# Hybrid attention block on 8 cores: the forget gate's sums, the first gate step and two small pieces of VectorE's work stand elsewhere in the order

## Chip, cores and metric

One Trainium2 chip; the program runs on 8 cores at once. The metric is the device time of the slowest core in microseconds (us). The cores exchange nothing: each projects keys and values for all 2048 tokens and attends from its own 256 rows.

## What is computed

```python
def reference(x, c, w_in, w_out, rel_bias, ..., ln_g, ln_b):
    ada = silu(c) @ w_ada + b_ada
    shift, scale, gate = split(ada, 3)
    h = layernorm(x) * (1 + scale) + shift
    aq, ak, av, ag, bq, bk, bv, bg, bf = split(h @ w_in)
    ya = diff_attention(aq, ak, av, rel_bias, lam, ...)       # 4 heads, softmax 1 - lam * softmax 2
    log_f = log_sigmoid(bf + b_forget)                        # one value per token and B head
    # forgetting attention: 8 heads of 64, cf = cumsum(log_f) over the tokens
    #   logits = q k / 8 + cf[query] - cf[key], causal
    yb = forgetting_attention(bq, bk, bv, log_f)
    y = concat(ya * silu(ag), yb * silu(bg)) @ w_out
    return layernorm_affine(ALPHA * x + gate * y, ln_g, ln_b)
```

x is 2048 x 1024, everything float32. The sum cf over the tokens is what the kernel calls running sums.

## The kernel before

Nothing is scheduled by a program: each of five engines runs a list of instructions written out by hand, in that order, and semaphores alone tie them together. An instruction that waits holds up all that stand behind it on its engine.

**Start.** The 16 token tiles come in four chunks of 512 tokens. For a chunk VectorE takes statistics (`half_stats`: bn_stats; `statistics`: bn_aggr, L924), ScalarE the inverse deviation (L682, L684), VectorE one Newton step on it (`deviation`, L931 to L935, each step waiting for the last), and both normalize (L942, L776). TensorE then transposes (`transpose_x`, L1374) one of 8 columns of 128 of the chunk at a time, a tile t = 0 to 31, into one of three banks `st`. ScalarE writes the modulated values (`modulate`, L701), ScalarE or for t from 14 on VectorE the rounded top part `h_hi` (L705, L948), GpSimd the rest `h_lo` = modulated - `h_hi` (L623), and TensorE multiplies both with the first key weights (`key_products`, L1470 to L1472) and, four tiles at a time, forms the forget logits (`forget_logits`, L1485). In its list the transposes of tile t+3 stand ahead of the products of tile t. Weights are split into top and rest too: `w_hi` on ScalarE (L692), `w_lo` = `w_raw` - `w_hi` in two halves, `split_w_lo(b)` on VectorE (L961) or `split_lo(b)` on GpSimd (L616). Blocks are numbered K, Q, V, G for group 0, 1, ...: block 1 holds the query weights of group 0.

**Groups.** Eight groups of attention follow, kinds A (g = 0 to 3, one differential head) and B (g = 4 to 7, two forgetting heads). Of group g TensorE's list has: V projections with the 16 score products (`score`, L1531) between them, the transposes of V (`turn_v`, L1554), G; then K(g+1) chunk 0, `spread_sum(g)` (L1582, the softmax denominators), K(g+1) chunks 1 to 3 and Q(g+1) with the 16 products `values(g, t)` (L1569) between. A score product waits for a bank out of three: the one of three tiles earlier must have been copied by ScalarE (`s_out`, L752), which waits for VectorE's mask and maximum (`mask_and_max`, L1124, L1131).

VectorE's list of a group: `mask_and_max`, `subtract_max` (L1153), in group 0 `log_forget` (the log sigmoid, its last instruction is L1101 and raises `lf_ready`), `mix_maps` (L1196 to L1201, the two softmaxes made one), `silu_gate` (L1164 to L1168), `invert_denominator` (L1189), `split_w_lo` for the values of the next group (L961), and `finish_group` (L1183, L1185, which needs the last value product). In group 0 two more stand behind it: `decay_columns`, which turns the running sums into a decay column of each token tile (a memset, 15 additions of 128x8 at L1112, each waiting for the last, and L1113), and `add_gate(0)` (L1238), the first of 16 steps of a sum for the last gate, whose weights come through two tiles of `y_t`.

TensorE forms the running sums (`running_sums`, L1518 and L1519: two products of 128x128 with `log_f`) at the end of group 0, into one of the two `misc` banks, which are handed out in the order of the list `misc_uses`. `log_f` lies in a corner of `y_t`, which `add_gate(0)` overwrites. The columns of decay are first read in group 4.

Of the kernel before, what the change touches and what calls it, by code (L numbers as in the profile page):

```python
# [22 lines left out]
P = 128  # L23
# [86 lines left out]
def misc_uses():  # L110
    uses = [("ZT", 0, pair) for pair in range(NC // 2)]
    for g in range(GROUPS):
        uses.append(("VT", g, 0))
        if 1 <= g <= A_HEADS:
            uses.append(("SS", g - 1, 0))
        uses += [("T", g, 0), ("VT", g, 1), ("VT", g, 2), ("VT", g, 3)]
        if g in (2, 4):
            uses.append(("GC", (g - 2) // 2, 0))
        uses.append(("DN", g, 0))
        if g == 0:  # L120
            uses.append(("CS", 0, 0))
    return uses
# [47 lines left out]
def build(nc, x, x_own, columns, early_cols, w_blocks, w_out, rel_bias, w_ada, w_gate, ln_g, ln_b, consts,  # L170
          selectors, out, gate_scratch):
    ctx = ExitStack()
    with ctx:
# [118 lines left out]
        lf_ready = sem("lf_ready")  # L292
        cs_read = sem("cs_read")
# [197 lines left out]
        def misc_read(n):  # L491

            kind, a, b = MISC[n]
            return {"ZT": (z_ready, b + 1), "VT": (v_ready, NC * a + b + 1), "T": (max_read, a + 1), "CS": (cs_read, 1),
                    "SS": (ss_read, a + 1), "DN": (dn_read, a + 1),
                    "GC": (gate_cols, a + 1)}[kind]
# [406 lines left out]
        def _(dve):  # L903
# [124 lines left out]
            for n in range(2, 2 * TPC):  # L1028
                half_stats(2, n)
            for t in range(PAIRED - 2, PAIRED):  # L1030
                split_h(t)
            statistics(2)
# [25 lines left out]
            for t in range(PAIRED, NC * KT):  # L1058
# [13 lines left out]
                if ch == NC - 1 and k == 3:  # L1072
                    split_w_lo(1)
                if ch == 2 and k == KT - 1:
                    take_z(0)
            lambdas()
# [25 lines left out]

            def decay_columns():

                u = use("CS", 0)
                dve.wait_ge(misc_done, u + 1)
                inner = misc[u % 2][:, 0:P].rearrange("p (t h) -> p t h", h=B_HEADS)
                total = misc[u % 2][:, P:2 * P].rearrange("p (t h) -> p t h", h=B_HEADS)
                before = rms_inv[:, 0:P].rearrange("p (t h) -> p t h", h=B_HEADS)
                link(dve.memset(before[:, 0, :], 0.0))  # L1110
                for t in range(1, NTT):
                    link(dve.tensor_tensor(before[:, t, :], before[:, t - 1, :], total[:, t - 1, :], ALU.add))  # L1112
                dve.scalar_tensor_tensor(decay[:, :, :], inner, -1.0, before, ALU.mult, ALU.subtract).then_inc(cs_read, 1)  # L1113
                dve.wait_ge(cs_read, 1)
# [114 lines left out]
            def add_gate(n):  # L1229
# [3 lines left out]
                if n:  # L1233
                    dve.wait_ge(gate_acc, n)
                if k:
# [12 lines left out]
            for g in range(GROUPS - 1):  # L1248
# [23 lines left out]
                if step:  # L1272
                    add_gate(step + 2)
                if kinds[g] == "A":
# [6 lines left out]
                if kinds[g] == "A":  # L1281
                    invert_denominator(g)
                if step:
                    add_gate(step + 4)
                if kinds[g] == "A":
                    split_w_lo(block_of("V", g + 1))
                finish_group(g)
                if kinds[g] == "B":
                    split_w_lo(block_of("V", g + 1))
                if g == 0:  # L1290
                    decay_columns()
                    add_gate(0)

# [71 lines left out]
        def _(pe):  # L1365
# [147 lines left out]
            def running_sums():  # L1513

                dst = take_misc(use("CS", 0))
                pe.wait_ge(lf_ready, 1)
                flat = log_f.rearrange("p t h -> p (t h)")
                pe.matmul(dst[:, 0:P], upto, flat, start=True, stop=True)  # L1518
                pe.matmul(dst[:, P:2 * P], ones[:, :], flat, start=True, stop=True).then_inc(misc_done, 1)  # L1519
# [37 lines left out]
            def values(g, t):  # L1557

                if t == 0:

                    pe.wait_ge(sub_done, NTT * (g + 1))
                if kinds[g] == "A":
# [44 lines left out]
            for g in range(GROUPS - 1):  # L1607
# [21 lines left out]
                if kinds[g] == "A":  # L1629
                    project("K", g + 1, 0)  # L1630
                    spread_sum(g)
                    project("K", g + 1, 1)
# [12 lines left out]
                if g == 0:  # L1645
                    running_sums()
# [93 lines left out]
```

## Time and profile before

| | |
|---|---|
| three runs, slowest core | 644.91 us median (644.88 to 646.22) |
| the profiled execution | 647.79 us |
| its span, core 0, the slowest | 646.0 us (the eight: 641.4 to 646.0) |
| TensorE matmuls, busy | 602.1 us, 93% of the span |
| VectorE / ScalarE / GpSimd, busy | 406.7 / 254.6 / 192.9 us |
| mean granted TensorE clock, core 0 | 0.985 of full speed |

The span goes from the first to the last instruction of a core, and the profiled execution's own time has another 1.8 us around it. Times below are in us from the span's start on core 0.

### The profile page before, as it was taken

To read this page: it belongs to the slowest core of one execution; us is meant where nothing else is said; L and a number is where in the kernel's file an instruction comes from. 1 tells how busy PE (TensorE), PEld (TensorE's weight loads), DVE (VectorE), ACT (ScalarE), POOL (GpSimd) and SP (SyncE) were. 2 spreads that over 40 slices of the span, in tenths; PEclk is the share of its full clock that TensorE was granted. 3 is DMA by queue.
4 is the path that set the end of the run, shared out by engine and by line. 5 is a ranking of instruction groups with operands and counts; after the bars stand their busy time and mean duration, and the time that the engine had idled before them with its cause. 6 is when DMAs were issued, how large, how long until landed. Compare 5 with 4: busy or idle time off the path is not lost.

```text
span 646.0 us, 9226 instructions; the slowest of 8 cores (641.4 to 646.0 us)
## 1 busy us (share of the span) xinstructions
PE 602.1 (93%) x3226; PEld 482.4 (75%) x3226; DVE 406.7 (63%) x963; ACT 254.6 (39%) x582; POOL 192.9 (30%) x206
## 2 busy tenths in 40 slices
PE   0579799999999999999999999999999999999994
PEld 0166466888788887888788878887888788878783
DVE  3787865479567865686668766715561556145867
ACT  1476763361145114421443145404550445047600
POOL 0147373071015401450126002700180018005910
PEclk9969999999999999999999999999999999999998
DMA  7999202020201111020203010202020102004801
GB/s 216 325 302 279 71 2 65 1 83 1 72 10 61 55 37 62 21 95 17 83 17 98 17 66 1 66 1 66 1 66 1 65 2 66 1 32 156 269 1 65
DMA packets 22862, 47.07 MB, mean 73 GB/s; under 512 B 2336, under 2 KB 6688, under 8 KB 22816
## 3 DMA queue, kind: packets, MB, share of 16 engines
q1 hardware_dynamic: 22816, 46.48, 22.8%
q8 instruction: 26, 0.43, 0.3%
q14 instruction: 20, 0.16, 0.1%
HBM read 45.42 MB, written 1.05 MB: 72 GB/s over the span
## 4 chain that ended last, share of the span: by engine, by line
PE 86%; DVE 4%; DMA 3%; POOL 2%; issue 1%; ACT 1%; SPq 1%; DVEq 0%; POOLq 0%; ACTq 0%
PE proj L1441 20%; PE proj L1443 19%; PE proj L1442 19%; PE st L1531 9%; DMA w_ada_sb<-in_w_ada 3%; PE po L1569 3%; PE misc L1554 2%; PE po L1575 2%; PE st L1374 1%; PE po L1547 1%; POOL h_lo L623 1%; PE misc L1485 1%; POOL acc_den L653 1%; PE proj L1470 1%; SPq L512 1%
## 5 line engine op out<-in xcount | busy, mean ns | idle before, releaser
L1441 PE MATMUL proj<-h_hi,w_hi 128*128 128x512 f32 (+1 forms) x608 | 265.8, 437 | 0.0
L1442 PE MATMUL proj<-h_lo,w_hi 128*128 128x512 f32 (+1 forms) x608 | 225.2, 370 | 0.0
L1443 PE MATMUL proj<-h_hi,w_lo 128*128 128x512 f32 (+1 forms) x608 | 225.0, 370 | 0.0
L1441 PEld LDWEIGHTS proj<-h_hi,w_hi 128*128 128x128 f32 x608 | 115.0, 189 | 22.8 <-issue 8.5
L1442 PEld LDWEIGHTS proj<-h_lo,w_hi 128*128 128x128 f32 x608 | 115.3, 190 | 20.8 <-issue 7.3
L1443 PEld LDWEIGHTS proj<-h_hi,w_lo 128*128 128x128 f32 x608 | 114.7, 189 | 20.3
L616 POOL TENSOR_TENSOR w_lo<-w_raw,w_hi 128x512 fp32r<-128x512 f32 x32 | 40.5, 1288 | 276.4 <-ACT w_hi L692 251.8
L653 POOL TENSOR_TENSOR acc_den<-scores,acc_den 128x448 f32<-128x448 f32 (+6 forms) x104 | 83.5, 803 | 15.2 <-POOL acc_den L653 0.4
L1531 PE MATMUL st<-q_pad,k_t 128*128 128x512 f32 (+15 forms) x256 | 81.1, 399 | 1.4 <-ACT scores L752 1.4
L714 ACT ACTIVATE k_t<-proj 128x512 f32<-128x512 f32 x32 | 19.1, 596 | 140.8 <-PE proj L1443 136.8
L761 ACT ACTIVATE scores<-scores 128x512 f32<-128x512 f32 (+15 forms) x128 | 44.8, 421 | 39.9 <-DVE scores L1153 38.9
L961 DVE TENSOR_TENSOR w_lo<-w_raw,w_hi 128x512 fp32r<-128x512 f32 x32 | 26.6, 873 | 52.4 <-ACT w_hi L692 52.4
L1153 DVE TENSOR_TENSOR scores<-scores,po 128x512 f32<-128x512 f32 (+15 forms) x128 | 46.5, 431 | 20.0 <-PE po L1547 17.3
L1124 DVE TENSOR_TENSOR st<-st,table 128x32 f32<-128x32 f32 (+1 forms) x128 | 27.5, 215 | 49.9 <-PE st L1531 49.7
L1531 PEld LDWEIGHTS st<-q_pad,k_t 128*128 128x128 f32 x256 | 47.5, 189 | 13.0 <-ACT scores L752 1.9
L756 ACT ACTIVATE scores<-st,decay 128x256 f32<-128x256 f32 (+15 forms) x128 | 40.4, 372 | 27.0 <-DVE acc_max L1138 20.6
L752 ACT ACTIVATE scores<-st 128x512 f32<-128x512 f32 (+7 forms) x64 | 25.2, 398 | 44.9 <-DVE acc_max L1131 44.9
L1138 DVE SCALAR_TENSOR_TENSOR acc_max<-st,decay,acc_max 128x240 f32<-128x240 f32 (+14 forms) x120 | 36.6, 346 | 2.3 <-DVE st L1124 0.2
L692 ACT ACTIVATE w_hi<-w_raw 128x512 fp32r<-128x512 f32 x64 | 36.7, 624 | 0.4 <-DMA w_raw<-in_w_blocks 0.2
L1374 PE MATMUL st<-consts_sb,early_hi 128*128 128x128 f32 x64 | 11.7, 324 | 21.4 <-ACT early_hi L776 19.4
L644 POOL COPY acc_den<-scores 128x32 f32<-128x32 f32 x8 | 1.7, 214 | 92.5 <-ACT scores L761 92.5
L1131 DVE TENSOR_TENSOR acc_max<-st,acc_max 128x480 f32<-128x480 f32 (+14 forms) x60 | 25.5, 425 | 5.8 <-DVE st L1124 0.4
(203 smaller groups left out, 784.8 us busy)
## 6 DMA issues: line engine op xcount, KB each, us to landing
w_raw<-in_w_blocks SPq DMA_DIRECT2D x32, 512.0 KB, 4.0
w_ada_sb<-in_w_ada SPq DMA_DIRECT2D x32, 256.0 KB, 12.6
early_hi<-in_x SPq DMA_DIRECT2D x8, 512.0 KB, 11.7
y_t<-in_w_gate SPq DMA_DIRECT2D x16, 256.0 KB, 3.0
late_lo<-in_x SPq DMA_DIRECT2D x4, 512.0 KB, 9.0
late_hi<-in_w_out SPq DMA_DIRECT2D x4, 512.0 KB, 6.5
late_lo<-in_w_out SPq DMA_DIRECT2D x4, 512.0 KB, 7.2
y_t<-in_x SPq DMA_DIRECT2D x2, 512.0 KB, 12.2
```

The costliest lines, as they stand in the source:

```text
L616: pool.tensor_tensor(w_lo[:, b % 3, ks], w_raw[:, b % 3, ks], w_hi[:, hi_slot(b), ks].bitcast(F32), ALU.subtract).then_inc(w_ready_p, 1)
L653: pool.tensor_tensor(part, score_tile(t), part, ALU.add).then_inc(den_step, 1)
L692: act.activation(w_hi[:, hi_slot(b), w_part(part)], w_raw[:, b % 3, w_part(part)], ACT.Copy).then_inc(w_hi_done, 1)
L756: act.activation(dst[:, m, :], src[:, m, :], ACT.Identity, bias=decay[:, t, head:head + 1]).then_inc(s_out, 1)
L761: act.activation(score_tile(t), score_tile(t), ACT.Exp).then_inc(prob_ready, 1)
L1124: dve.tensor_tensor(part[:, :, 0:width], part[:, :, 0:width], extra, ALU.add).then_inc(near_added, 1)
L1138: ins = dve.scalar_tensor_tensor(far[:, m, :], part[:, m, :], col, far[:, m, :], ALU.add, ALU.max)
L1153: dve.tensor_tensor(score_tile(t), score_tile(t), by_map(po)[:, :, OWN * t:NQ], ALU.subtract).then_inc(sub_done, 1)
L1441: pe.matmul(out_ap, w_hi[:, hi_slot(b), k, :], hi, start=(k == 0), stop=False)
L1442: pe.matmul(out_ap, w_hi[:, hi_slot(b), k, :], lo, start=False, stop=False)
L1443: ins = pe.matmul(out_ap, w_lo[:, b % 3, k, :], hi, start=False, stop=(k == KT - 1))
L1531: pe.matmul(by_map(st[n % 3], t), k_t[:, t * P:(t + 1) * P], q_pad[:, :, OWN * t:NQ], start=True, stop=True).then_inc(s_done, 1)
```

## The change

- `running_sums` moves up on TensorE, behind `spread_sum(0)`, and writes to the bank `po` in place of a `misc` bank. It now waits for the last `subtract_max` of group 0 and for `lf_ready`, and raises a new semaphore `sums_done`. The use "CS" goes from the list of `misc` uses.
- VectorE copies the sums from `po` to SBUF (`take_running_sums`, a new instruction) ahead of `mix_maps(0)`; every first value product of a group waits for that copy too (`cs_read`).
- `decay_columns` reads that copy and stands ahead of `finish_group(0)`; `add_gate(0)` stands ahead of `split_w_lo` of group 1's values, and waits for `sums_done`.
- `split_w_lo(1)`, the rest of group 0's query weights, moves from the middle of the fourth chunk (behind tile 27 of 31) to behind its last tile.
- `statistics(2)` moves ahead of the two `h_hi` of tiles 14 and 15.

```diff
-        if g == 0:
-            uses.append(("CS", 0, 0))
...
             for n in range(2, 2 * TPC):
                 half_stats(2, n)
+            statistics(2)
             for t in range(PAIRED - 2, PAIRED):
                 split_h(t)
-            statistics(2)
             deviation(2)
...
-                if ch == NC - 1 and k == 3:
-                    split_w_lo(1)
                 if ch == 2 and k == KT - 1:
                     take_z(0)
+            split_w_lo(1)
             lambdas()
...
+            def take_running_sums():
+
+                dve.wait_ge(sums_done, 1)
+                dve.tensor_copy(rms_inv, po[:, 0:2 * P]).then_inc(cs_read, 1)
+
             def decay_columns():
 
-                u = use("CS", 0)
-                dve.wait_ge(misc_done, u + 1)
-                inner = misc[u % 2][:, 0:P].rearrange("p (t h) -> p t h", h=B_HEADS)
-                total = misc[u % 2][:, P:2 * P].rearrange("p (t h) -> p t h", h=B_HEADS)
-                before = rms_inv[:, 0:P].rearrange("p (t h) -> p t h", h=B_HEADS)
+                dve.wait_ge(cs_read, 1)
+                inner = rms_inv[:, 0:P].rearrange("p (t h) -> p t h", h=B_HEADS)
+                total = rms_inv[:, P:2 * P].rearrange("p (t h) -> p t h", h=B_HEADS)
+                before = inv[:, 0:P].rearrange("p (t h) -> p t h", h=B_HEADS)
...
+                if g == 0:
+                    take_running_sums()
                 if kinds[g] == "A":
                     mix_maps(g)
                 silu_gate(g)
...
                 if kinds[g] == "A":
                     invert_denominator(g)
+                if g == 0:
+                    add_gate(0)
...
                 if kinds[g] == "A":
                     split_w_lo(block_of("V", g + 1))
+                if g == 0:
+                    decay_columns()
                 finish_group(g)
                 if kinds[g] == "B":
                     split_w_lo(block_of("V", g + 1))
-                if g == 0:
-                    decay_columns()
-                    add_gate(0)
...
             def running_sums():
 
-                dst = take_misc(use("CS", 0))
+                pe.wait_ge(sub_done, NTT)
                 pe.wait_ge(lf_ready, 1)
                 flat = log_f.rearrange("p t h -> p (t h)")
-                pe.matmul(dst[:, 0:P], upto, flat, start=True, stop=True)
-                pe.matmul(dst[:, P:2 * P], ones[:, :], flat, start=True, stop=True).then_inc(misc_done, 1)
+                pe.matmul(po[:, 0:P], upto, flat, start=True, stop=True)
+                pe.matmul(po[:, P:2 * P], ones[:, :], flat, start=True, stop=True).then_inc(sums_done, 1)
...
                     pe.wait_ge(sub_done, NTT * (g + 1))
+                    pe.wait_ge(cs_read, 1)
...
                     project("K", g + 1, 0)
                     spread_sum(g)
+                    if g == 0:
+                        running_sums()
```

On VectorE, at the end of group 0, the program of before has this order (`work` holds the denominators, the squares and the sums; the last row is the first of group 1):

```order
L1189 RECIPROCAL work<-misc 128x256
L961 TENSOR_TENSOR w_lo<-w_raw,w_hi 128x512 x2
L1183 TENSOR_TENSOR work<-po,work 128x256
L1185 TENSOR_TENSOR work<-work 128x256
L1110 MEMSET work 128x8
L1112 TENSOR_TENSOR work<-work,misc 128x8 x15
L1113 SCALAR_TENSOR_TENSOR decay<-misc,work 128x128
L1238 TENSOR_SCALAR y_t<-y_t,silu_c 128x512
L1124 TENSOR_TENSOR st<-st,table 128x2x32
```

and the changed one, from the same place on VectorE, this one:

```order
L1190 RECIPROCAL work<-misc 128x256
L1241 TENSOR_SCALAR y_t<-y_t,silu_c 128x512
L960 TENSOR_TENSOR w_lo<-w_raw,w_hi 128x512 x2
L1112 MEMSET work 128x8
L1114 TENSOR_TENSOR work<-work 128x8 x15
L1115 SCALAR_TENSOR_TENSOR decay<-work 128x128
L1184 TENSOR_TENSOR work<-po,work 128x256
L1186 TENSOR_TENSOR work<-work 128x256
L1125 TENSOR_TENSOR st<-st,table 128x2x32
```

The gate step and the 17 instructions of the decay now stand ahead of the two that need the last value product, and nothing stands between these two and the first mask of group 1.

On TensorE the changed program has this behind the first chunk of K(1), where before only the first row and the projection stood:

```order
L1588 MATMUL misc<-acc_den,ones 128x512
L1523 MATMUL po<-y_t,consts_sb 128x128
L1524 MATMUL po<-y_t,ones 128x128
L1446 MATMUL proj<-h_hi,w_hi 128x512
L1447 MATMUL proj<-h_lo,w_hi 128x512
```

The two products of the running sums went there from between the last value product of group 0 and the first score product of group 1.

On VectorE, in the fourth chunk of the start, before:

```order
L1055 TENSOR_REDUCE y_t<-misc 128x32 x2
L948 TENSOR_SCALAR h_hi<-st,scale,shift 128x512 x4
L961 TENSOR_TENSOR w_lo<-w_raw,w_hi 128x512 x2
L948 TENSOR_SCALAR h_hi<-st,scale,shift 128x512 x4
L977 TENSOR_SCALAR norm_col<-columns_sb 128x1
L979 TENSOR_TENSOR neg_lam<-lam_sum 128x1
```

and now:

```order
L1054 TENSOR_REDUCE y_t<-misc 128x32 x2
L947 TENSOR_SCALAR h_hi<-st,scale,shift 128x512 x8
L960 TENSOR_TENSOR w_lo<-w_raw,w_hi 128x512 x2
L976 TENSOR_SCALAR norm_col<-columns_sb 128x1
L978 TENSOR_TENSOR neg_lam<-lam_sum 128x1
```

The eight `h_hi` of the chunk now follow each other, and the two halves of the query weights' rest come behind the eighth.

## Rows read from the trace of the kernel before

**Rows 1.** The page, part 4: the chain that ended last, by engine.

```profile
PE 86%; DVE 4%; DMA 3%; POOL 2%; issue 1%; ACT 1%; SPq 1%; DVEq 0%; POOLq 0%; ACTq 0%
```

**Rows 2.** TensorE's waits from 100 to 180: total, times, longest, us.

```profile
PE st L1531 <- ACT scores L752: 1.4, 1, 1.4
```

**Rows 3.** Timeline of TensorE, groups 1 and 2: start, duration, [idle before <-releaser].

```profile
171.16 0.47 PE L1518 MATMUL misc<-y_t,consts_sb 128*128 128x128 f32 x2
...
171.68 1.02 PE L1531 MATMUL st<-q_pad,k_t 128*128 128x512 f32 x2
...
177.79 0.97 PE L1531 MATMUL st<-q_pad,k_t 128*128 128x416 f32 x2 [1.45 <-ACT scores L752]
...
192.19 0.60 PE L1554 MATMUL misc<-consts_sb,v_t 128*128 128x128 f32 x4
...
240.02 1.10 PE L1531 MATMUL st<-q_pad,k_t 128*128 128x512 f32 x2
...
258.91 0.60 PE L1554 MATMUL misc<-consts_sb,v_t 128*128 128x128 f32 x4
```

**Rows 4.** Timeline of VectorE from the end of group 0.

```profile
171.41 0.42 DVE L1183 TENSOR_TENSOR work<-po,work 128x256 f32<-128x256 f32 x1 [4.50 <-PE po L1569]
...
172.36 2.92 DVE L1112 TENSOR_TENSOR work<-work,misc 128x8 f32<-128x8 f32 x15
...
175.64 0.49 DVE L1238 TENSOR_SCALAR y_t<-y_t,silu_c 128x512 f32<-128x512 f32 x1
```

**Rows 5.** Timeline of VectorE and TensorE in the middle of group 0.

```profile
145.86 1.25 DVE L1101 SCALAR_TENSOR_TENSOR y_t<-work 128x128 f32<-128x128 f32 x1
147.37 1.76 DVE L1196 RECIPROCAL work<-misc 128x256 f32<-128x256 f32 x1 [0.26 <-PE misc L1582]
...
150.15 0.42 DVE L1201 TENSOR_TENSOR scores<-scores 128x256 f32<-128x256 f32 x1
...
153.34 0.59 PE L1569 MATMUL po<-scores,v 128*128 128x256 f32 x2
...
161.38 1.76 DVE L1189 RECIPROCAL work<-misc 128x256 f32<-128x256 f32 x1
165.62 1.29 DVE L961 TENSOR_TENSOR w_lo<-w_raw,w_hi 128x512 fp32r<-128x512 f32 x2 [2.48 <-ACT w_hi L692]
```

**Rows 6.** Timeline of VectorE, GpSimd and TensorE, fourth chunk, tiles 27 to 31.

```profile
91.36 2.37 DVE L961 TENSOR_TENSOR w_lo<-w_raw,w_hi 128x512 fp32r<-128x512 f32 x2
91.53 1.66 POOL L623 TENSOR_TENSOR h_lo<-work,h_hi 128x512 fp32r<-128x512 f32 x1 [0.20 <-DVE h_hi L948]
...
93.24 0.50 PE L1470 MATMUL proj<-h_hi,w_hi 128*128 128x512 f32 x1
...
94.54 4.99 POOL L623 TENSOR_TENSOR h_lo<-more_mod,h_hi 128x512 fp32r<-128x512 f32 x4 [1.35 <-DVE h_hi L948]
...
95.13 0.66 PE L1374 MATMUL st<-consts_sb,late_lo 128*128 128x128 f32 x4
...
96.64 0.81 DVE L948 TENSOR_SCALAR h_hi<-st,scale,shift 128x512 fp32r<-128x512 f32 x1 [0.74 <-ACT more_mod L701]
...
99.58 0.50 PE L1470 MATMUL proj<-h_hi,w_hi 128*128 128x512 f32 x1 [0.28 <-POOL h_lo L623]
```

**Rows 7.** Timeline of VectorE and GpSimd: third chunk, and one later row.

```profile
61.29 1.53 DVE L948 TENSOR_SCALAR h_hi<-st,scale,shift 128x512 fp32r<-128x512 f32 x2 [0.41 <-ACT more_mod L701]
62.18 2.52 POOL L623 TENSOR_TENSOR h_lo<-more_mod,h_hi 128x512 fp32r<-128x512 f32 x2 [0.23 <-DVE h_hi L948]
63.82 0.90 DVE L931 TENSOR_TENSOR newton<-rstd 128x4 f32<-128x4 f32 x1 [0.67 <-ACT rstd L684]
...
97.54 0.76 DVE L979 TENSOR_TENSOR neg_lam<-lam_sum 128x1 f32<-128x1 f32 x1
```

**Rows 8.** Stretches: length, busy us (PE, PEld, DVE, ACT, POOL), PEclk, DMA share, GB/s.

```profile
36.00:46.20 10.20, 8.12 (x29) 6.41 (x28) 9.05 (x15) 6.22 (x10) 5.84 (x5) 0.51 1.01 293
80.40:84.00 3.60, 3.60 (x18) 1.99 (x18) 1.80 (x6) 1.75 (x3) 2.64 (x3) 0.53 0.01 5
```

More of the change, by code:

```diff
@@ L292, in build @@
         lf_ready = sem("lf_ready")
+        sums_done = sem("sums_done")
         cs_read = sem("cs_read")
@@ L493, in misc_read @@
             kind, a, b = MISC[n]
-            return {"ZT": (z_ready, b + 1), "VT": (v_ready, NC * a + b + 1), "T": (max_read, a + 1), "CS": (cs_read, 1),
+            return {"ZT": (z_ready, b + 1), "VT": (v_ready, NC * a + b + 1), "T": (max_read, a + 1),
                     "SS": (ss_read, a + 1), "DN": (dn_read, a + 1),
@@ L1112, in decay_columns @@
                     link(dve.tensor_tensor(before[:, t, :], before[:, t - 1, :], total[:, t - 1, :], ALU.add))
-                dve.scalar_tensor_tensor(decay[:, :, :], inner, -1.0, before, ALU.mult, ALU.subtract).then_inc(cs_read, 1)
-                dve.wait_ge(cs_read, 1)
+                link(dve.scalar_tensor_tensor(decay[:, :, :], inner, -1.0, before, ALU.mult, ALU.subtract))
             def mask_and_max(g):
@@ L1234, in add_gate @@
                     dve.wait_ge(gate_acc, n)
+                else:
+                    dve.wait_ge(sums_done, 1)
                 if k:
@@ L1644, in _ @@
                     project("K", g + 1, NC - 1)
-                if g == 0:
-                    running_sums()
             def out_half(rt, g, hf):
```

## Prediction, written before the changed kernel was run

> **What bounds the kernel now.** I read the chain that ended last first: 86% of it is TensorE [rows 1], so an edit is worth what it takes out of TensorE's list or out of its waits. TensorE's own waits come next. Behind the start there is one wait of over 0.3 us until the last group: a score product of group 1 that waits 1.4 us for ScalarE's copy [rows 2]; the same row, with the same 1.4, stands in the answers of all eight cores. The third view is the timeline around the three places that the change touches: the end of group 0 [rows 3 to 5], the fourth chunk [rows 6] and the third [rows 7]. In the two chunks the reader should watch GpSimd: one of its `h_lo` takes 1.26 (2.52 for two) [rows 7], and the key products of TensorE wait for it.
>
> **The change part by part.**
>
> *1. Decay and gate step ahead of `finish_group(0)`.* Before, VectorE gets the last value product at 171.41 and spends 0.84 on it and its square; then come 15 additions (2.92), the last decay step, and the gate step, at 175.64 for 0.49 [rows 4]. So the first mask of group 1 starts near 176.1. Its scores lie ready since about 172.7 (171.68 + 1.02), and the fourth score product, which needs the first one's bank, goes at 177.79 after 1.45 of idling [rows 3]. The price is best taken from the next group, which has the same list without the decay: from its first score product to the transposes of V there are 258.91 - 240.02 = 18.89, in group 1 there are 192.19 - 171.68 = 20.51 [rows 3]. The difference is **1.62**.
>
> Does it go away? The moved work needs VectorE's time between 162 and 172. From the `invert_denominator` at 161.38 (1.76) on, all is up to 0.95 later than before (below): it ends near 164.1, the gate step near 164.6. `split_w_lo` waits for ScalarE, itself behind TensorE's Q projection, which is 0.52 later (below): 165.62 + 0.52 + 1.29 = 167.4 [rows 5]. The decay takes 175.64 - (171.41 + 0.84) = 3.4 [rows 4] and ends at 170.8. The last value product comes at 171.41 + 0.52 = 171.93, so 1.1 is left. The first mask then starts at 172.8, 3.3 earlier; that frees the bank at 177.79 - 3.3 = 174.5, and TensorE would reach the fourth score product at 177.79 - 1.6 = 176.2. I take all of 1.62; if VectorE were late by more than 1.1 + 1.7, the stall would start to come back.
>
> The additions now read both operands from SBUF, where one came from PSUM. The Trainium skill (SBUF — State Buffer, Who interferes with whom) says that a VectorE instruction with two SBUF inputs and a GpSimd one that reads SBUF exclude each other for a whole instruction. By that rule each of the 15 could cost up to one GpSimd operation; that part of the rule has nothing to act on here. In the trace GpSimd runs nothing between its weight halves of group 0 and those of group 1, so the cost is nothing.
>
> *2. Running sums earlier.* The two products took 171.68 - 171.16 = 0.52 [rows 3]; they come out there and go in behind `spread_sum`: sum **0**, and everything on TensorE between is 0.52 later. New is that TensorE waits for `lf_ready`, behind which all projections queue. It is raised at 145.86 + 1.25 = 147.11, while the denominators' product is finished for VectorE at 147.37 [rows 5]. TensorE issues the next product a little before one is finished, so the wait is between 0 and 0.2; I take **0.05 lost**, as the two times are in the right order. The copy of the sums is not in the trace of before: 128x256 out of PSUM. The nearest row is L1183, also 128x256 with a PSUM input, 0.42 [rows 4]; below it lies nothing. VectorE starts `mix_maps` when the sums are done and copied, 0.52 + 0.42 = 0.95 later than 147.37. The first mixed tile was ready at 150.57 and TensorE asked for it at 153.34 [rows 5]; it will be ready at 151.5 and asked for at 153.9. Cost nothing; without that cover it would be 0.95. The new `cs_read` wait of the value products is over by 148.3 and costs nothing.
>
> Dropping "CS" from the `misc` list makes the following uses wait for uses that are older still, so nothing. The gate weights' next load is issued when the step is done rather than at 176, but a weight block stands ahead of it on the DMA queue; no consumer waits for either.
>
> *3. Query weights behind the fourth chunk.* VectorE did the two halves at 91.36, in 2.37, and the port shows: GpSimd's `h_lo` of tile 27 beside them took 1.66 rather than 1.25, and `h_hi` of tile 28 came so late that GpSimd then idled 1.35; from there its four `h_lo` ran back to back (4.99), and the last key product could start at 99.58 only [rows 6]. Without the halves GpSimd's chain starts 1.7 sooner (92.8 for 94.54), but that isn't the gain, since tile 31 has a path of its own. Its transposes stand behind the products of tile 27 (93.24 to 95.13); those start between 0 and 0.41 earlier (what GpSimd is spared); other transposes stand ahead of them in TensorE's list and eat some of it, so I take 0.3. `h_hi` of tile 31 then goes from 96.64 to 96.34. The halves now follow at once, at 96.34 + 0.76 (1.53 for two) [rows 7] = 97.10, and take the same shape against GpSimd's last `h_lo` as they did at 91.36, where GpSimd was done at 91.53 + 1.66 = 93.19, 1.83 behind their start. So the last `h_lo` ends at 98.93 and the last product starts at 98.98: **0.60** gained. Bounds: 1.0 if GpSimd goes first (it is spared 0.41), 0 if both halves go ahead of it (0.65 more, half of the 1.29 at 165.62) [rows 5].
>
> The query weights are then ready at 97.10 + 2.37 = 99.5. The Q projection starts 1.89 behind the last key product (as 95.13 is behind 93.24), at 100.9. Nothing waits.
>
> *4. Statistics sooner.* The four bn_aggr (some 0.4) fit into the 0.41 for which VectorE idles ahead of `h_hi` of tile 14 at 61.29; they used to end at 63.82 - 0.67 = 63.15, and ScalarE's two steps made up the 0.67 [rows 7]. So the Newton steps could start at 62.8 rather than 63.82. But GpSimd holds two `h_lo` from 62.18 to 64.70, and the first Newton step, of 4 columns, took 0.90, that is until 64.72, when GpSimd was through [rows 7]. Started at 62.8 the first step gets in between the two `h_lo` at 63.4, as the 128x1 operation at 97.54 did (0.76, to 98.30, the border of two `h_lo`); the second step then waits until 64.7. Only one step out of five has got ahead: **0.20**, the spacing of linked small steps (2.92 / 15) [rows 4]. Below it lies 0 (the step isn't let in), above it 1.8 (64.72 - 62.96, no blocking at all). I take 0.20 as both blockings are in rows. Behind it the chunk's chain is one of VectorE, ScalarE and TensorE in turn, and carries it.
>
> The page named above has it that whoever starts first holds the port for the whole instruction; the trace agrees (0.90 for an operation of which 15 take 2.92).
>
> **Sum.** 1.62 + 0.60 + 0.20 - 0.05 = 2.37. The profiled execution took 647.79, so a like one takes 645.4. The median of the runs is 644.91; the terms are waits that every core has, so I subtract the same: **642.5**.
>
> **Rivals.**
>
> *A. The port does not block the third chunk's steps* (part 4 is worth up to 1.8): 644.91 - 4.0 = 640.9. For it: nothing but that the arbiter isn't seen with a second waiting step. Against: three rows with full blocking. Chance 0.07.
>
> *B. The clock.* TensorE's clock fell to 1.2 GHz twice in the start, from 36.0 to 46.2 and from 80.4 to 84.0 (0.51 and 0.53 of 2.4 GHz) [rows 8], each time behind a stretch with many gaps. The change puts one gap of perhaps 1.5 (an estimate: the four of 0.3 in one, and what tile 31 is late) ahead of the last key product. Against: the gap of 1.45 at 176 left the clock at full speed. If it fell for 3.6, half of that would be lost: 642.5 + 1.8 = 644.3. Chance 0.10.
>
> *C. Only the boundary pays*, parts 3 and 4 give nothing (both halves ahead of GpSimd, step not let in): 644.91 - 1.6 = 643.3. Chance 0.10.
>
> *D. Slower.* The same fall at the same gap, but as long as the trace's longest, 10.2: 5.1 lost, 642.5 + 5.1 = 647.6. It decides from a fall of 7.4 on (half of it is the 2.4 gained and 1.3 of slowing). Chance 0.03.
>
> *E. The boundary stall stays in part*, because VectorE's list ahead of `finish_group` is longer than I think (over 2.8 us more): 1.62 goes and 644.1 is left. Against: the working above. Chance 0.05.
>
> **Numbers.** The forecast has 0.65: its own range, from part 3 at 0 to 1.0 and part 4 at 0 to 0.5, is 641.8 to 643.4. With B, C and half of A the range is 641.3 to 644.2. A measurement of this kernel tells about 0.2% (1.3 us) from no change: forecast, A and C are faster (0.82), and some of E and B too: 0.84 in all. Within 0.2% are most of B and E: 0.12. Slower is D and what I have not seen: 0.04.
>
> **What the changed kernel's profile would show.** Part 1: no wait of TensorE for a score copy in group 1, and 18.9 from its first score product to the transposes of V; the first mask within 1.5 of the last value product. Part 2: between the denominators' product and K(1) chunk 1 TensorE idles under 0.2. Part 3: VectorE's `h_hi` of the fourth chunk without a hole, the last key product some 0.8 earlier (with part 4), one gap of 1.5 before it, Q without a wait. Part 4: the first two Newton steps both stretched, the last 0.2 earlier. I would be wrong if a fall of the clock stood behind 97, if `mix_maps` came later than TensorE's first value product, or if the copy of the sums took over a microsecond.

## Result and the profile after

The changed kernel took 643.41 us (median of 11 runs), the kernel before 645.74 us in the same comparison: a ratio of 0.9963, 95% interval 0.9953 to 0.9973. (The ratios, here and below, leave out the few executions in which cores of one die showed a lower clock and took some per cent longer, here one of the changed kernel and two of the kernel before; the medians hold them.) That is 2.4 us less, where 2.37 was forecast; the median stands 0.9 above the forecast because the kernel before measured 0.8 above the median on which the forecast stood. The profiled execution took 643.17 us.

The page of the changed kernel first: the span, TensorE's busy time, and the granted clock in 40 slices.

```profile
span 641.4 us, 9234 instructions; the slowest of 8 cores (638.6 to 641.4 us)
PE 599.1 (93%) x3226; PEld 481.5 (75%) x3226; DVE 406.2 (63%) x964; ACT 254.4 (40%) x582; POOL 193.1 (30%) x206
PEclk9969999999999999999999999999999999999998
PE 87%; SPq 3%; DVE 3%; DMA 2%; POOL 2%; ACT 1%; issue 1%; DVEq 0%; POOLq 0%
```

TensorE still makes 87% of the chain that ended last [rows 1]. Now its waits, from the start of the last key products to far into the groups (total, times, longest):

```profile
PE proj L1475 <- POOL h_lo L622: 1.3, 1, 1.3
```

The 1.4 us for a score copy [rows 2] are gone, and one wait of 1.3 us stands ahead of the last key product: the new gap, forecast at "perhaps 1.5".

The timeline of TensorE on core 6, the slowest, at the places of [rows 3] and around the running sums (L1588 is `spread_sum`, L1523 and L1524 the sums, L1575 a value product, L1536 a score product; start, duration, [idle before]):

```profile
143.28 1.02 PE L1588 MATMUL misc<-acc_den,ones 128*128 128x512 f32 x2
144.14 0.38 PE L1523 MATMUL po<-y_t,consts_sb 128*128 128x128 f32 x2
144.36 0.39 PE L1524 MATMUL po<-y_t,ones 128*128 128x128 f32 x2
144.50 0.48 PE L1446 MATMUL proj<-h_hi,w_hi 128*128 128x512 f32 x1
...
168.55 1.10 PE L1536 MATMUL st<-q_pad,k_t 128*128 128x512 f32 x2
...
173.13 0.86 PE L1536 MATMUL st<-q_pad,k_t 128*128 128x416 f32 x2
```

No idle time stands in brackets. The fourth score product comes 4.58 behind the first; before it was 6.11 [rows 3]. VectorE, at the end of group 0:

```profile
142.46 0.36 DVE L1099 SCALAR_TENSOR_TENSOR y_t<-work 128x128 f32<-128x128 f32 x1
144.78 0.42 DVE L1104 COPY work<-po 128x256 f32<-128x256 f32 x1 [1.96 <-PE po L1524]
...
162.94 1.29 DVE L960 TENSOR_TENSOR w_lo<-w_raw,w_hi 128x512 fp32r<-128x512 f32 x2 [1.57 <-ACT w_hi L691]
164.29 2.97 DVE L1114 TENSOR_TENSOR work<-work 128x8 f32<-128x8 f32 x15
167.30 0.29 DVE L1115 SCALAR_TENSOR_TENSOR decay<-work 128x128 f32<-128x128 f32 x1
168.83 0.42 DVE L1184 TENSOR_TENSOR work<-po,work 128x256 f32<-128x256 f32 x1 [1.24 <-PE po L1575]
169.69 0.23 DVE L1125 TENSOR_TENSOR st<-st,table 128x64 f32<-128x64 f32 x1
```

The copy took 0.42, as its nearest row had it [rows 4]. The decay steps are done 1.24 before the last value product is (1.1 in the forecast), and the first mask starts 0.86 behind that product; in [rows 4] even the gate step ahead of it began only 4.23 behind.

The first row of this fence is the step that raises `lf_ready`. In the kernel before, it stood like this on core 6, whose `spread_sum` starts at 144.43:

```profile
143.61 0.36 DVE L1101 SCALAR_TENSOR_TENSOR y_t<-work 128x128 f32<-128x128 f32 x1
```

So it takes 0.36 and is over nearly half a microsecond before `spread_sum` starts, on seven of the eight cores; the 1.25 of [rows 5] stands on core 0 alone.

The third and the fourth chunk on the same core, VectorE and GpSimd, then TensorE's last key product:

```profile
59.99 2.53 POOL L622 TENSOR_TENSOR h_lo<-more_mod,h_hi 128x512 fp32r<-128x512 f32 x2 [0.24 <-DVE h_hi L947]
60.55 0.75 DVE L930 TENSOR_TENSOR newton<-rstd 128x4 f32<-128x4 f32 x1
61.33 1.21 DVE L931 SCALAR_TENSOR_TENSOR newton<-mean_var,newton 128x4 f32<-128x4 f32 x1
62.57 0.17 DVE L932 TENSOR_SCALAR newton<-newton 128x4 f32<-128x4 f32 x1
...
93.96 0.81 DVE L947 TENSOR_SCALAR h_hi<-st,scale,shift 128x512 fp32r<-128x512 f32 x1 [1.47 <-ACT more_mod L700]
94.68 2.35 DVE L960 TENSOR_TENSOR w_lo<-w_raw,w_hi 128x512 fp32r<-128x512 f32 x2
94.85 1.64 POOL L622 TENSOR_TENSOR h_lo<-more_mod,h_hi 128x512 fp32r<-128x512 f32 x1 [0.67 <-DVE h_hi L947]
96.54 0.51 PE L1475 MATMUL proj<-h_hi,w_hi 128*128 128x512 f32 x1 [1.33 <-POOL h_lo L622]
```

The reader should see a step of four columns that takes 1.21 beside GpSimd and its like that takes 0.17 as soon as GpSimd is through (59.99 + 2.53 = 62.52). Both blockings of part 4 (a VectorE step held up by GpSimd) are there, the first to the border of the two `h_lo`, the second to the end. At 94.68 the weight halves take the shape of [rows 6], with GpSimd's last `h_lo` at 1.64.

**Where the time came from.** The same distances can be read on every core of both kernels, and those of this table agree between the eight cores within a few hundredths:

| distance, us | before | after | gained |
|---|---|---|---|
| `h_hi` of tile 14 to the last Newton step | 4.07 | 3.87 | 0.20 |
| `h_hi` of tile 27 to the last key product | 8.95 | 8.27 | 0.68 |
| last key product to Q | 1.89 | 1.89 | 0 |
| `spread_sum(0)` to the first value product | 7.03 | 7.45 | -0.42 |
| from there to the first score product of group 1 | 18.34 | 17.81 | 0.53 |
| from there to the transposes of V | 20.51 | 18.89 | 1.62 |
| sum | | | 2.61 |

Nothing of it is given back behind: from the transposes of V to the end of a core there are 453.8 before and 454.0 after (medians of the eight cores).

### The profile page after: what moved, and what is told of

The parts are those of the page before. It is cut to its first block, busy times and chain, and to the rows that moved or that the text cites. A ratio compares the mean times of both kernels' runs of the same rounds, so it can differ in the third digit from the quotient of the medians.

```text
span 641.4 us, 9234 instructions; the slowest of 8 cores (638.6 to 641.4 us)
## 1 busy us (share of the span) xinstructions
PE 599.1 (93%) x3226; PEld 481.5 (75%) x3226; DVE 406.2 (63%) x964; ACT 254.4 (40%) x582; POOL 193.1 (30%) x206
## 3 DMA queue, kind: packets, MB, share of 16 engines
q1 hardware_dynamic: 22816, 46.48, 22.7%
## 4 chain that ended last, share of the span: by engine, by line
PE 87%; SPq 3%; DVE 3%; DMA 2%; POOL 2%; ACT 1%; issue 1%; DVEq 0%; POOLq 0%
PE proj L1446 20%; PE proj L1448 19%; PE proj L1447 19%; PE st L1536 9%; PE po L1575 3%; SPq L525 2%; PE misc L1559 2%; DMA w_ada_sb<-in_w_ada 2%; PE po L1581 2%; PE st L1379 2%; PE misc L1490 1%; PE po L1552 1%; PE proj L1475 1%; POOL acc_den L652 1%; PE proj L1476 1%
## 5 line engine op out<-in xcount | busy, mean ns | idle before, releaser
L1536 PE MATMUL st<-q_pad,k_t 128*128 128x512 f32 (+15 forms) x256 | 81.0, 398 | 0.0
L1536 PEld LDWEIGHTS st<-q_pad,k_t 128*128 128x128 f32 x256 | 47.5, 188 | 11.3 <-ACT scores L755 0.6
L755 ACT ACTIVATE scores<-st,decay 128x256 f32<-128x256 f32 (+15 forms) x128 | 40.5, 373 | 26.9 <-DVE acc_max L1139 20.5
```

The lines of the kernel that those rows point to most:

```text
L755: act.activation(dst[:, m, :], src[:, m, :], ACT.Identity, bias=decay[:, t, head:head + 1]).then_inc(s_out, 1)
L1536: pe.matmul(by_map(st[n % 3], t), k_t[:, t * P:(t + 1) * P], q_pad[:, :, OWN * t:NQ], start=True, stop=True).then_inc(s_done, 1)
```

## Experiments

All ratios are to the kernel before, measured beside it; the changed kernel's is 0.9963.

**e1 to e3: the parts alone.** e1 is the changed kernel with parts 3 and 4 undone, e2 the kernel before with part 3 alone, e3 with part 4 alone.

```diff
 e2:
-                if ch == NC - 1 and k == 3:
-                    split_w_lo(1)
...
+            split_w_lo(1)
             lambdas()
 e3:
+            statistics(2)
             for t in range(PAIRED - 2, PAIRED):
                 split_h(t)
-            statistics(2)
```

> The changed kernel with two parts undone: the query weights' rest stands in the fourth chunk again, the third chunk's statistics behind the two h_hi. Only the part around the end of group 0 is left. My theory: 1.5 to 1.7 us faster than before (ratio 0.9975), no wait of TensorE for a score copy in group 1, and from group 1's first score product to the transposes of V 18.9. Rival (the boundary stall was a symptom and the time comes back later, most of the gain being the two small parts): under 0.8 us faster, and a new wait of TensorE of over 0.5 us behind 190.

> The kernel before with one edit, the query weights' rest behind the last tile of the fourth chunk. My theory: 0.6 to 0.7 us faster (ratio 0.999), from h_hi of tile 27 to the last key product 8.3 where the kernel before has 8.95, the last h_lo of GpSimd 1.64 long. Rival (the gain is GpSimd's whole earlier start): 1.7 us faster and 7.3 between the same two instructions.

> The kernel before with one edit, the third chunk's bn_aggr ahead of the h_hi of tiles 14 and 15. My theory: 0.2 us faster, which the runs alone cannot tell from nothing; in the trace h_hi of tile 14 to the last Newton step 3.87 where before has 4.07, with the first and the second step both held up by GpSimd. Rival (no holding up): 1.8 us faster and 2.3 between the two.

| | median us | ratio (95%) | what its distances show |
|---|---|---|---|
| e1 | 643.75 | 0.9969 (0.9958 to 0.9981) | 18.89 and 17.81 in the groups; 4.07 and 2.94 in the chunks, as before |
| e2 | 644.53 | 0.9983 (0.9973 to 0.9994) | `h_hi` of tile 31 to the last key product 2.58 for 2.94; groups as before |
| e3 | 645.07 | 0.9990 (0.9981 to 0.9999) | last Newton step 3.87 for 4.07; all else as before |

The kernel before stood at 645.79 beside them. The ratios are worth 2.0, 1.1 and 0.6 us; each distance moves in the kernel with its part and in no other, so the parts are independent, and about two thirds of the gain is the boundary of the groups. The single ratios are too wide to size parts of 0.2 and 0.7; the distances do that. The span of a middling core agrees with them: its median over the runs of the ratio is 642.0 before, 640.35 in e1, 641.3 in e2 and 641.7 in e3, that is 1.65, 0.7 and 0.3 less.

**e4: the halves still later,** behind the small steps of `lambdas` and `bias_tables`.

```diff
-            split_w_lo(1)
             lambdas()
             bias_tables()
+            split_w_lo(1)
             split_w_lo(2)
```

> The changed kernel with the query weights' rest one place further back, behind the lambda and bias table steps of VectorE. My theory (part of what the last key product still waits is the half that VectorE takes from the port first): GpSimd's last h_lo 1.25 instead of 1.64, the last key product 0.4 us sooner, 0.4 us faster than the changed kernel if the Q projection still finds its weights in time; the tables' steps may be held by the port themselves. Rival (the last h_lo's 1.64 has another cause): the h_lo stays at 1.6 and the time at that of the changed kernel, or Q now waits and it is slower.

642.15 us, 0.9952 (0.9937 to 0.9967). VectorE and GpSimd of e4:

```profile
92.88 1.26 POOL L622 TENSOR_TENSOR h_lo<-more_mod,h_hi 128x512 fp32r<-128x512 f32 x1 [0.69 <-DVE h_hi L947]
92.90 1.26 DVE L978 TENSOR_TENSOR neg_lam<-lam_sum 128x1 f32<-128x1 f32 x1
94.20 0.15 DVE L979 TENSOR_SCALAR neg_lam<-neg_lam 128x1 f32<-128x1 f32 x1
94.86 1.29 DVE L960 TENSOR_TENSOR w_lo<-w_raw,w_hi 128x512 fp32r<-128x512 f32 x2
```

GpSimd's last `h_lo` is back at 1.26 (1.64 in the changed kernel), the last key product comes 2.21 behind `h_hi` of tile 31 for 2.58, and Q still follows at 1.89 with no wait. The price of blocking has moved to a step of one column, which took 1.26, and nobody on the way to the last key product or to Q waits for it.

**e5 and e11: how much slack the boundary has.** Reciprocals whose result is thrown away, three in e5 and one in e11, ahead of `finish_group(0)`:

```diff
                 if g == 0:
                     decay_columns()
+                    for _ in range(3):
+                        link(dve.reciprocal(o_t, tmp))
                 finish_group(g)
```

> The changed kernel with three reciprocals of 128x256 (a result that is thrown away; about 1.79 us each, 5.37 in all) put on VectorE between the decay steps and finish_group of group 0. It tests the slack of the boundary. My theory: VectorE has 1.24 us before the last value product and 1.73 more before TensorE's fourth score product of group 1 waits, 2.97 in all; so 5.37 - 2.97 = 2.4 us of stall come back at that one product, 21.3 us from the first score product of group 1 to the transposes of V (18.89 in the changed kernel), and the time is 2.4 us above the changed kernel's, about 645.8. Rival (VectorE's end of group 0 is not what the score product waited for): 18.9 and no change of the time. Rival (no slack at all): 24.3 and 648.8.

> The changed kernel with one reciprocal of 128x256 (1.79 us) between the decay steps and finish_group(0), where e5 had three. My theory: 1.79 is under the slack of 2.97 at the boundary, so TensorE has no wait there, 18.89 from the first score product of group 1 to the transposes of V, and no cost. Rival (the slack is only the 1.24 before the last value product): 0.55 of a wait, 19.4.

e11: 644.0 us in its one run; no wait of TensorE there, and 18.89 on all eight cores: the 1.79 us are free, and the rival of 0.55 falls. e5: 646.61 us, 1.0004 (0.9987 to 1.0021), with this wait on each of the eight cores:

```profile
PE st L1538 <- ACT scores L751: 2.3, 1, 2.3
```

The wait is what was forecast, 2.4 less 0.1. But from the first score product to the transposes of V the cores show 23.04, except core 2 with 21.39: 4.15 and 2.50 above 18.89, where 2.4 was forecast. Stretches of core 0 and of core 2 (length, busy us, granted clock in the column behind POOL's):

```profile
176.00:178.00 2.00, 2.00 (x7) 1.37 (x5) 1.09 (x3) 1.15 (x3) 0.00 (x0) 0.63 0.00 0
178.00:180.00 2.00, 2.00 (x5) 1.32 (x4) 0.79 (x2) 0.49 (x1) 0.00 (x0) 0.52 0.00 0
```

```profile
176.00:178.00 2.00, 2.00 (x9) 1.40 (x8) 1.09 (x4) 0.94 (x2) 0.00 (x0) 1.00 0.00 0
178.00:180.00 2.00, 2.00 (x11) 1.57 (x9) 1.37 (x4) 0.53 (x2) 0.00 (x0) 1.00 0.00 0
```

Behind the wait TensorE's clock fell to its lower level, 1.2 GHz, on seven cores of eight, for some 3.4 us, and that cost 1.65 more: a stall of 2.3 us cost 4.15 there, and 2.50 on core 2. The wait being 2.3 where 5.4 was put in, the slack is 3.1 in all.

**e6: the sums early, the decay and gate steps left where they were.**

```diff
-                if g == 0:
-                    add_gate(0)
...
-                if g == 0:
-                    decay_columns()
                 finish_group(g)
...
+                if g == 0:
+                    decay_columns()
+                    add_gate(0)
```

> The changed kernel with the decay columns and the first gate step put back behind finish_group(0); the running sums stay early and are copied. With the two other parts of the change in it. My theory: the stall of 1.62 at the fourth score product is the work of the decay and gate steps alone, so it comes back (20.5 from the first score product of group 1 to the transposes of V), and the time is 1.6 above the changed kernel's, about 645.0. The early sums themselves gain 0.1: from spread_sum to the first value product 7.45, from there to the first score product of group 1 17.8 (7.03 and 18.34 before). Rival (the place of the sums on TensorE is what took away the stall): 18.9.

645.49 us, 1.0001 (0.9984 to 1.0019). The stall is back, and it is longer than in the kernel before:

```profile
175.05 0.96 PE L1535 MATMUL st<-q_pad,k_t 128*128 128x416 f32 x2 [1.95 <-ACT scores L751]
```

The distance is 21.1 on four cores (0, 3, 5 and 6), not 20.5, and 22.7 on the other four, where the clock fell as in e5 (0.90, 0.50 and 0.75 from 172 to 178 on core 1, against 1.00 throughout on core 0). So the theory is right in what makes the stall and wrong in the size. The sums stood ahead of a product that had to wait anyway; moved up, their half microsecond is no longer under the wait. With the stall in place the early sums lose 0.5 (`spread_sum` to the transposes of V: 45.88 before, 46.38 in e6), and the steps moved ahead of `finish_group` are worth 2.22.

**e7 and e8: the Newton steps without the port.** ScalarE leaves the square of its first value in PSUM, and every VectorE step of the third and fourth chunk reads at most one operand from SBUF. e8 has e4's later halves too.

```diff
+                if ch >= 2:
+                    act.wait_ge(rstd_ready, 2 * ch + 2 + (ch == 3))
+                    act.activation(po[:, 2 * P:2 * P + TPC], rstd[:, :], ACT.Square).then_inc(rstd_ready, 1)
...
+                if ch >= 2:
+                    step, root = (po[:, 2 * P + i * TPC:2 * P + (i + 1) * TPC] for i in range(2))
+                    link(dve.scalar_tensor_tensor(step, mean_var[:, :, 1], LN_EPS, step, ALU.add, ALU.mult))
+                    link(dve.tensor_scalar(step, step, -0.5, 1.5, ALU.mult, ALU.add))
+                    link(dve.tensor_tensor(root, rstd[:, :], step, ALU.mult))
+                    link(dve.tensor_copy(rstd[:, :], root))
+                    dve.scalar_tensor_tensor(mean_rstd[:, :], mean_var[:, :, 0], -1.0, root, ALU.mult, ALU.mult).then_inc(norm_ready, 1)
+                    return
...
                 pe.wait_ge(mod_ready, 2 * PIECES)
+                pe.wait_ge(norm_ready, 3)
```

The last line makes TensorE's small products of `near_bias`, which write to `po` too, wait for the third chunk's last step. The wait never held them: on core 0 that step ended at 59.24 in e7 and at 60.04 in e9 (below), and they started at 61.13 and 60.60 with no idle time ahead.

> The changed kernel with the Newton steps of the third and fourth chunk's statistics kept in PSUM: ScalarE writes the square of its first value to the bank po (one more operation of 4 columns), and no VectorE step has two SBUF inputs; one copy more. My theory (a VectorE step with two SBUF inputs waits for a whole GpSimd operation, one with a PSUM input does not): the steps take about 0.2 each beside GpSimd's h_lo; from h_hi of tile 14 to the last step 3.87 falls to about 2.6 in the third chunk, though TensorE works off transposes of its own there, so that perhaps 0.6 of it reaches TensorE, and a little more in the fourth chunk: the time is 0.5 to 1.5 below the changed kernel's, about 642.4. Rival (the steps were long for another reason, such as semaphores between them): steps as long as before, and with ScalarE's operation and the copy more, 0.3 to 0.6 later.

> e4 and e7 together: Newton steps in PSUM, and the query weights' rest split behind lambdas and bias_tables. My theory: the two gains lie in different chunks and add up: 0.38 (last key product) and 0.5 to 1.5 (Newton steps) below the changed kernel, about 642.0 or less, the fastest of all. Rival: a chain sooner in the third chunk is given back before the fourth ends, so it equals e4.

e7: 640.97 us, 0.9918 (0.9888 to 0.9947). e8: 640.58 us, 0.9916 (0.9883 to 0.9949). GpSimd and VectorE of e7, at the place of the first four rows of the fence on the chunks above:

```profile
58.23 2.53 POOL L622 TENSOR_TENSOR h_lo<-more_mod,h_hi 128x512 fp32r<-128x512 f32 x2 [0.24 <-DVE h_hi L958]
58.78 0.16 DVE L935 SCALAR_TENSOR_TENSOR po<-mean_var,po 128x4 f32<-128x4 f32 x1
58.98 0.17 DVE L936 TENSOR_SCALAR po<-po 128x4 f32<-128x4 f32 x1
59.18 0.17 DVE L937 TENSOR_TENSOR po<-rstd,po 128x4 f32<-128x4 f32 x1
59.38 0.16 DVE L938 COPY rstd<-po 128x4 f32<-128x4 f32 x1
59.58 0.16 DVE L939 SCALAR_TENSOR_TENSOR mean_rstd<-mean_var,po 128x4 f32<-128x4 f32 x1
```

All five run inside GpSimd's two `h_lo` at 0.16 to 0.17. It is the same arithmetic beside the same GpSimd work, but for the square, which ScalarE now makes, and a copy; the second of the steps, a `SCALAR_TENSOR_TENSOR` that took 1.21 with both inputs in SBUF, is the first here and takes 0.16 with one in PSUM. So it was the second SBUF input that held it up. The last step comes 2.24 behind `h_hi` of tile 14 for 3.87. The next row on VectorE, on the same core, is the normalization, whose one tensor input and output lie in SBUF:

```profile
59.65 2.37 DVE L952 TENSOR_SCALAR early_hi<-early_hi,mean_var,rstd 128x1024 f32<-128x1024 f32 x2
```

Its first half took 1.65, until just behind GpSimd's second `h_lo`, and its second 0.80; in the changed kernel, with GpSimd idle, both took 0.80. So one SBUF input isn't safe for every VectorE operation. The time fell by more than the 0.5 to 1.5 forecast, for a reason that I hadn't put down. TensorE of the changed kernel (core 1), ahead of transposes of the third chunk that wait for a bank which an `h_hi` behind the fourth chunk's Newton steps frees, and of e7 (core 0) at the same place:

```profile
74.29 0.63 PE L1379 MATMUL st<-consts_sb,early_hi 128*128 128x128 f32 x4 [1.32 <-DVE h_hi L947]
```

```profile
72.56 0.63 PE L1390 MATMUL st<-consts_sb,early_hi 128*128 128x128 f32 x4 [0.53 <-DVE h_hi L958]
```

and the stretch behind it, 66 to 80 us, on the same cores in the same order (the granted clock is third from the end):

```profile
66.00:80.00 14.00, 10.17 (x53) 5.60 (x46) 10.65 (x25) 8.71 (x14) 8.63 (x7) 0.88 0.07 23
```

```profile
66.00:80.00 14.00, 10.71 (x58) 6.91 (x59) 10.32 (x27) 11.15 (x19) 9.14 (x8) 1.00 0.07 25
```

Ahead of the fall in the changed kernel, TensorE idles 0.70, 0.45, 0.63, 1.32 and 0.63, 3.73 in sum; in e7 it is 0.70, 0.45, 0.63, 0.53 and 0.63, 2.94 in sum, on seven cores (core 0 alone has 0.40 more). In the profiles the clock fell between 66 and 84 on all eight cores of the kernel before, on six of the changed kernel, and on none of e7 or e8. All kernels of this document together: with the gap of 1.3 (before, changed, e1 to e6, e11) a fall came on 58 of 72 cores, with 0.53 in its place (e7 to e10) on one of 32. How many cores fall changes from execution to execution: e1, whose start is that of the kernel before, had three of eight. From `h_hi` of tile 14 to that of tile 31 there are 34.7 to 34.9 in the changed kernel with a fall, 33.24 without one (cores 0 and 7), and 32.28 in e7 (seven cores; 32.61 on core 0): 0.96 is the chain, the other 1.6 the clock, on the cores that had a fall. The timed runs point the same way: a core's mean clock over the whole span, which other falls enter too, is 0.987 or more in 41 of 88 cases for the changed kernel and in 57 of 64 for e7 and e8, and the median span of a core is 640.1 in the changed kernel, 637.35 in e7 and 637.0 in e8.

**e9: part 4 undone in e7. e10: e8 again, with more rounds.**

```diff
-            statistics(2)
             for t in range(PAIRED - 2, PAIRED):
                 split_h(t)
+            statistics(2)
```

> e7 (Newton steps in PSUM) with statistics(2) put back behind the two h_hi of tiles 14 and 15, that is with part 4 undone. My theory (part 4 was worth only 0.20 because the port held the second step until GpSimd was through): with the steps free of the port the whole second of the earlier statistics counts, so without it h_hi of tile 14 to the last step is 1.0 longer than e7's 2.24, about 3.3, and the time 0.5 to 1.5 above e7's; where the chain is that much later, TensorE's gap in the third chunk may bring the fall of the clock back on some cores. Rival (statistics sooner are worth 0.2 whatever the port does): 2.45, and the time of e7.

> The kernel of e8 once more, with more rounds, since it is the version that is to be kept. Both theories: 640.6 or so; 0.992 of before. The clock: granted clock of 0.987 or more on nearly all cores, since no gap of TensorE in the third chunk is long enough for a fall there.

e9: 640.13 us, 0.9934 (0.9918 to 0.9949). My theory fell. The last step does come 1.31 later (3.55 for 2.24), but at `h_hi` of tile 31 only 0.22 of it is left (32.50 for 32.28). ScalarE's first `modulated` of the third chunk in e9 and in e7, both core 0:

```profile
63.21 0.78 ACT L703 ACTIVATE acc_max<-st,shift,scale 128x512 f32<-128x512 f32 x1 [0.28 <-PE st L1390]
```

```profile
63.50 0.78 ACT L703 ACTIVATE acc_max<-st,shift,scale 128x512 f32<-128x512 f32 x1 [1.38 <-PE st L1390]
```

With the normalized chunk ready 1.31 sooner, ScalarE only idles 1.10 longer for TensorE's transposes, and those come straight behind the 16 small products of `near_bias` (61.13 to 62.99) without a gap: TensorE's own list is what is late next. So earlier statistics are worth 0.2 with the port and 0.2 without it. In e9 against the kernel before, the steps in PSUM gain 0.52 in the third chunk and 0.80 in the fourth (last step to last step, 10.20 for 11.00): more of e7's gain came from the fourth chunk's steps than from the third's.

e10: 640.39 us, 0.9929 (0.9917 to 0.9942), 4.6 us below the kernel before. One core of the profile had a fall, so one can come without the long gap; 33 of 40 cases are at 0.987 or more. Of e8's later halves, the 0.37 stands in the distance (2.21 for 2.58), but e7 and e8 can't be told apart in time.

## Why the prediction was right, and where it was not

- **Part 1, 1.62.** Measured 1.62 on all cores. Taking the price from the next group, which has the same list without the decay, gave it exactly. The slack of 1.1 + 1.7 was 1.24 + 1.7: 1.79 us more cost nothing (e11), and 5.4 brought 2.3 of stall (e5), which puts it at 3.1. Rival E fell. The 1.62 is the net of two things that I had not kept apart: 2.22 for the moved steps, and 0.6 that the stall grows because the scores come sooner (e6).
- **Part 2, 0 and 0.05 lost: a term mis-sized.** No wait for `lf_ready` is seen; VectorE was done at 142.82, before `spread_sum` started at 143.28. The 0.05 was read off core 0 of the kernel before, where the last step of the log sigmoid took 1.25 beside GpSimd's weight half [rows 5]; on the other seven cores it took 0.36, and nothing was close. The sums cost 0.42 where they went in and gave 0.53 where they came out, so 0.11 was gained. Behind another product of plain 32-bit operands the pair takes 0.36 (144.14 to 144.50) rather than 0.52; that this neighbour is the reason isn't tested. And "comes out there" holds only together with part 1: alone, the pair comes out from under a wait and loses 0.5. The later `mix_maps`, the new wait of the value products and the copy cost nothing, as forecast.
- **Part 3, 0.60.** Measured 0.68, for the steps forecast: `h_hi` of tile 31 is 0.32 sooner (0.3), the last `h_lo` took 1.64 (1.66), Q does not wait. The bound of 1.0 is what e4 reached, by 0.37 more.
- **Part 4, 0.20.** Measured 0.20, with the first step let in at the border of two `h_lo` (0.75 long) and the second held for all of the next (1.21). The Trainium skill (SBUF — State Buffer, Who interferes with whom) has it that a VectorE instruction with at most one SBUF input does not contend with GpSimd, outside the modes that take both ports, which a `tensor_scalar` can enter. The trace agrees on both: 0.16 to 0.17 for 1.21 in e7, and 1.65 for 0.80 in e7's normalization. What was wrong behind this term is its bound: rival A's 1.8 for steps without blocking can't be had at this place. e7 and e9 show that 1.31 sooner here is 0.22 at the end of the fourth chunk, since TensorE's own list stands next.
- **The clock, rivals B and D.** The new gap of 1.33 was followed by full speed on every core, so neither came. Their mechanism is real, though: gaps of 1.95 and 2.3 in a like place were followed by a fall on four and on seven cores of eight (e6, e5), for 1.62 to 1.65 each. The fall of [rows 8] at 80.4, which I only took as a warning, is a part of the time that this region can give back: it follows the gaps between the third chunk's tiles, and with the longest of them shortened it was gone on 31 of 32 cores (e7 to e10).
- **The sum.** 2.37 forecast, 2.61 by the distances (0.16 more from part 2, 0.08 from part 3), 2.4 by the ratio, and 1.9 by the median span of a core (640.1, against 642.0 for the kernel before in the rounds of e1 to e3). The distances are sure to a few hundredths, the time is not. How much of it is owed to the clock in the early chunks, which falls on some cores and not on others from run to run, the runs of the changed kernel alone don't settle.

## What to carry to other kernels

Price a stall by the distance between two fixed instructions in a neighbouring stage that lacks it, and don't book work moved out from under that stall as a gain: alone it only lengthens the wait. Look for tiny VectorE steps with two SBUF operands beside GpSimd work; each can cost a whole GpSimd operation, and here one operand in PSUM freed it. A TensorE wait near 2 us is dearer than it looks, as a fall of the clock can nearly double its price. Read a duration on more than one core before a term rests on it.

## What the runs showed of the hardware

- A VectorE step that waits for GpSimd's port gets in between two GpSimd operations that stand ready back to back, and the next step is then held for the whole of the second: 0.75 and 1.21 for four columns; 1.26 for one column in e4. The same kind of step with one input in PSUM took 0.16 in the same place; a normalization with its one tensor input in SBUF took 1.65 for 0.80.
- The price of a gap of TensorE has a step in it. At the fourth score product 1.45 cost 1.62 on all eight cores (before), 1.95 cost 2.22 on four cores and 1.62 more on the other four (e6), 2.3 cost 2.50 on one and 1.65 more on seven (e5). The 1.33 ahead of the last key product was followed by full speed on all eight. The same gaps on the same kernel give a fall on one core and none on the next.
- Several shorter gaps in a row do it too: the stretch with idle times of 0.70, 0.45, 0.63, 1.32 and 0.63 went with a fall on six cores of eight (58 of 72 over all kernels that have it); with 0.53 in place of the 1.32, on one of 32. Whether it is the one long gap or the 0.8 less in sum isn't shown.
